# Eight more slots for expert loads, a branch moved, and new orders of work in a two-block transformer kernel

**Trace summary.** One profiled execution on the slowest core, in us unless ns is written; L12 is line 12 of the kernel. 1 busy time (PEld: TensorE's weight loads), 2 busy tenths in 40 slices (PEclk: granted clock), 3 DMA queues, 4 the chain that ended last, 5 costly groups with the idle time before them and its releaser, 6 DMA issues.

```text
span 2168.6 us, 34957 instructions
## 1 busy us (share of the span) xinstructions
PE 1707.3 (79%) x14842; PEld 1206.9 (56%) x14842; DVE 811.3 (37%) x1636; ACT 638.3 (29%) x1183; POOL 36.0 (2%) x62
## 2 busy tenths in 40 slices
PE   7967766777667876777677764988999788789997
PEld 7944333333337754333333332858998677479995
DVE  5853111111115444211111114675555555845554
ACT  4331000000013441100000002464444444644443
POOL 0000000000000000000000000010000100100000
PEclk9878889888987897887888897989999887989999
DMA  7246999999994323999999996544555542235550
GB/s 275 96 165 277 418 419 419 419 419 419 419 418 182 114 97 141 418 419 418 419 418 419 419 418 270 211 106 159 182 194 175 140 156 86 40 127 194 181 188 25
DMA packets 85123, 568.04 MB, mean 262 GB/s; under 512 B 9675, under 2 KB 14027, under 8 KB 18363
## 3 DMA queue, kind: packets, MB, share of 16 engines
q1 hardware_dynamic: 79888, 549.63, 64.2%
q0 software_dynamic: 4400, 14.55, 2.7%
q10 hardware_dynamic: 668, 1.49, 0.2%
HBM read 564.54 MB, written 1.10 MB: 261 GB/s over the span
## 4 chain that ended last, share of the span: by engine, by line
PE 45%; DMA 38%; DVE 9%; ACT 5%; issue 2%; POOL 0%; ACTq 0%; SPq 0%; DVEq 0%; POOLq 0%
DMA ring<-in_expert_w_up 14%; DMA ring<-in_expert_w_down 13%; PE ps L408 11%; DMA arena<-in_expert_w_down 6%; PE ps L429 6%; PE ps L430 6%; PE ps L431 6%; PE ps L452 5%; PE ps L906 4%; DMA arena<-in_expert_w_up 3%; PE ps L474 1%; DVE arena L1613 1%; DMA ring<-in_odd_w_qk 1%; DMA ring<-in_w_in_ab 1%; PE ps L890 1%
## 5 line engine op out<-in xcount | busy, mean ns | idle before, releaser
L363 DVE TENSOR_TENSOR wlo<-ring,whi 128x1024 fp32r<-128x1024 f32 x272 | 330.9, 1225 | 331.6 <-ACT whi L357 331.3
L906 PE MATMUL ps<-ring,arena 128*32 128x256 f32 x4096 | 303.1, 422 | 165.3 <-DMA ring<-in_expert_w_up 100.6
L357 ACT ACTIVATE whi<-ring 128x1024 fp32r<-128x1024 f32 x272 | 286.4, 1058 | 380.8 <-PE ps L431 203.4
L429 PE MATMUL ps<-XHL,wlo 128*128 128x256 f32 x1024 | 295.1, 288 | 22.4 <-DVE arena L1957 8.0
L906 PEld LDWEIGHTS ps<-ring,arena 128*32 128x32 f32 x4096 | 125.0, 118 | 316.1 <-DMA ring<-in_expert_w_up 142.1
L430 PE MATMUL ps<-XHL,whi 128*128 128x256 f32 x1024 | 293.2, 286 | 0.0
L431 PE MATMUL ps<-XHL,whi 128*128 128x256 f32 x1024 | 293.0, 286 | 0.0
L1260 DVE COPY arena<-ps 128x256 f32<-128x256 f32 x64 | 27.2, 424 | 512.1 <-PE ps L906 512.1
L429 PEld LDWEIGHTS ps<-XHL,wlo 128*128 128x128 f32 x1024 | 200.3, 196 | 25.5 <-issue 14.4
L430 PEld LDWEIGHTS ps<-XHL,whi 128*128 128x128 f32 x1024 | 200.3, 196 | 0.8
L431 PEld LDWEIGHTS ps<-XHL,whi 128*128 128x128 f32 x1024 | 200.0, 195 | 0.0
(11 more groups left out here) (317 smaller groups left out, 1963.1 us busy)
## 6 DMA issues: line engine op xcount, KB each, us to landing
ring<-in_expert_w_up SPq DMA_DIRECT2D x192, 1024.0 KB, 20.6
ring<-in_expert_w_down SPq DMA_DIRECT2D x64, 1024.0 KB, 21.3
arena<-in_expert_w_up SPq DMA_DIRECT2D x44, 1024.0 KB, 20.5
arena<-in_expert_w_down SPq DMA_DIRECT2D x42, 1024.0 KB, 21.3
R<-in_expert_w_down SPq DMA_DIRECT2D x22, 1024.0 KB, 21.0
ring<-in_w_ffn_gate SPq DMA_DIRECT2D x22, 1024.0 KB, 4.8
ring<-in_w_ffn_up SPq DMA_DIRECT2D x22, 1024.0 KB, 4.8
ring<-in_w_ffn_down SPq DMA_DIRECT2D x22, 1024.0 KB, 4.9
```

The source lines that it names most:

```text
L357: act.activation(hi, src, ACT.Copy).then_inc(*w_hi.up(k))
L363: dve.tensor_tensor(lo, src, hi.bitcast(F32), ALU.subtract).then_inc(*w_lo.up(k))
L429: pe.matmul(o, wl[:, c, cs_], XH[:, x, :], start=(x == 0), stop=False)
L906: m = pe.matmul(dst[WIN * j:WIN * j + WIN, :], x, w[:, 256 * j:256 * j + 256], start=first, stop=last)
```

**Old kernel.**

| | us |
|---|---|
| median of 3 runs | 2172.13 |
| the profiled execution | 2170.39, its span 2168.6 |
| TensorE busy | 1707.3 (79%) |
| VectorE busy | 811.3 (37%) |
| ScalarE busy | 638.3 (29%) |
| chain that ended last | PE 45%, DMA 38%, DVE 9%, ACT 5%, issue 2% |

**Reference program.**

```python
# convolution mixer: a three-tap path and a 31-tap path that is normalised over its channels
ya = b * conv3(c * v)
yb = silu(layer_norm(conv31(val * sigmoid(gate))))
# experts: the top two of the chosen group, weighted
for e in range(32):
    y[rows_of(e)] += w[rows_of(e), e] * (silu(x @ up_gate[e]) * (x @ up_value[e])) @ down[e]
# stick attention: z = scores, masked; a later key's softplus is summed over what stands between
a = exp(z - suffix_sum(softplus(z)));  o = a @ V
# softmax attention: row maximum taken away, exponential, sum, normalised
s = q @ k.T * scale + bias;  p = exp(s - max(s)) / sum(exp(s - max(s)))
```

**Change tried.**

1. Eight more slots exist for the loads of each expert stage: four over `whi` and `wlo`, two over `arena_r`, two over `XHL`. Each is filled once per stage, after the last use of what lies there, and isn't reused in the stage.
2. The conditional block for left-over rows stands after round 16 of 33 on all engines, not at the end.
3. The convolution's VectorE takes its taps and the mean ahead of the copies of bias tables; TensorE makes half of the 60 small table products after the sum; the first transfers of constants are issued by GpSimd, and ScalarE loads its table at the start.
4. In stick attention, rounds run in another order: scores ahead of softplus, the output at the end of a round.
5. In the softmax, one pass adds the bias and takes the row limit (on the negated scores), for each of the two halves; two passes with a maximum are gone.

```diff
+        xhl_slots = once_free("xhl_slots", 2)      # over XHL
+        w_slots = once_free("w_slots", 4)          # over whi, wlo
+        product_slots = once_free("product_slots", 2)   # over arena_r
...
-                    last_use[i] = (n - 0.5 if i == IN_R else n - 4.5, ("borrowed", L))
+                    order = n - 4.5 if i < IN_R else n - 0.7 if IN_W <= i < IN_XHL else n - 0.6 if i == IN_R else n - 0.5
+                    last_use[i] = (order, ("borrowed", L))
             i = min((i for i in last_use if i < NRING or n in expert), key=lambda i: last_use[i][0])
             slot_of.append(i)
             in_slot_before.append(last_use[i][1])
             last_use[i] = (n, n)
+            if i >= IN_W:
+                filled_once[L, i] = n
+                del last_use[i]
...
@@ sync_program
-                    if i == IN_R:
+                    if i >= IN_XHL:
+                        sp.wait_ge(*mm_done[(m[1], "logits"), "both"])
+                    elif i >= IN_W:
+                        sp.wait_ge(*mm_done["piece", segment_ends[m[1]] - 1])
+                    elif i == IN_R:
...
@@ moe_pe, and likewise in moe_act and moe_dve
                 if 2 <= n <= NE:
                     scatter(n - 2)
-            mm_done.mark((L, "main"))
-            pe.wait_ge(*vec_done[L, "overflow"])
-            o = ov[L]
-            with pe.If(some(pe)):
...
+                if n == OVERFLOW_AFTER:
+                    overflow()
             scatter(NE - 1)
...
@@ conv_pe
-            for tt in range(NT):
+            def compressed_bias(tt):
                 for c in range(NCMP):
...
+            compressed_bias(0)
             pe.wait_ge(*params_in["params"])
             pe.wait_ge(*rest_in["consts"])
             conv_sums(pe, ("conv", "sum"), cv_gc, 4, [...])
+            compressed_bias(1).then_inc(*mm_done.up(("bias", 2)))
             conv_sums(pe, ("conv", "squares"), cv_sq, 5, [...])
...
@@ scalar_program, pool_program
-            begin_act(act)
+            act.preload_act_table_set("sigmoid_and_others")
+            begin_pool(pool)
...
@@ stick_dve: order in a round n
-    o_lo(n - 4); log a(n - 3); softplus(n - 1); z(n)
+    log a(n - 3); z(n); softplus(n - 1); o_lo(n - 5)
@@ stick_act: order in a round n
-    o_hi(n - 4); exp a(n - 3); log(n)
+    exp a(n - 3); log(n); o_hi(n - 4)
@@ stick_pe: order in a round n
-    weigh(n - 4); attend(n - 3); score(n)
+    attend(n - 3); score(n); weigh(n - 4)
...
@@ Softmax.dve
-                        dve.tensor_tensor(scr, ps[n % 4][:, 0:384], self.bias(n)[:, ::-1], ALU.add)
+                        for tile, part_ in ((1, slice(0, S)), (0, slice(S, 384))):
+                            dve.tensor_tensor_reduce(scr[:, part_], ps[n % 4][:, part_], self.bias(n)[:, ::-1][:, part_], -1.0, BIG, ALU.add, ALU.min,
+                                                     mx_[:, tile:tile + 1])
                         if n >= 2:
                             inverse(n - 2)
-                        dve.wait_ge(*vec_done[name, "biased", n])
-                        dve.tensor_reduce(mx_[:, 1:2], scr[:, 0:S], AX.X, ALU.max, negate=True)
-                        if n >= 2:
                             scale(n - 2, 0)
-                        dve.tensor_reduce(mx_[:, 0:1], scr[:, S:384], AX.X, ALU.max, negate=True)
-                        if n >= 2:
                             scale(n - 2, 1)
```

More of the change, by code:

```diff
@@ L42 @@
 NB = 4
+OVERFLOW_AFTER = 16
 PC = 1024
@@ L185, in sb, with once_free @@
             return ctx.enter_context(nc.sbuf_tensor(name, shape, dt))
+        def once_free(name, n):
+            return nc.alloc_sbuf_tensor_at(name, [P, n, RW], F32, offset=nc.sbuf_base - 4 * n * RW)
         signals = []
@@ L231, in bass_two_blocks_kernel @@
                  + [arena[:, a:a + RW] for a in (SPARE_AT, SPARE_AT + RW)]
-                 + [R.rearrange("p a b -> p (a b)")])
-        IN_R = NRING + 2
+                 + [R.rearrange("p a b -> p (a b)")]
+                 + [w_slots[:, i, :] for i in range(4)] + [product_slots[:, i, :] for i in range(2)] + [xhl_slots[:, i, :] for i in range(2)])
+        IN_ARENA, IN_R, IN_W, IN_PRODUCT, IN_XHL = NRING, NRING + 2, NRING + 3, NRING + 7, NRING + 9
         ring_in = [signal(f"ring_in{i}") for i in range(len(slots))]
@@ L276, in moe_loads @@
                     blocks(I["expert_w_up"][layer, e], 0, 4, split=False, list_=expert)
+                if e == OVERFLOW_AFTER + 1:
+                    overflow_at[len(loads)] = layer
                 if e:
@@ L285, in plan_loads @@
             moe_loads(0)
-            overflow_at[len(loads) + NB // 2] = 0
             blocks(I["odd_w_qk"], 0, 8)
@@ L290, in plan_loads @@
             moe_loads(1)
-            overflow_at[len(loads) + NB // 2] = 1
             for i in range(DEPTH):
@@ L317, in bass_two_blocks_kernel @@
         whole_of = {"k": whole[0], "v": whole[1]}
-        slot_of, in_slot_before = [], []
+        slot_of, in_slot_before, filled_once = [], [], {}
         last_use = {i: (-NRING + i, None) for i in range(NRING)}
@@ L356, in split_hi @@
                     act.wait_ge(*mm_done["piece", k - NB])
+                for L in range(2):
+                    if k == segment_ends[L]:
+                        for i in range(IN_W, IN_PRODUCT):
+                            act.wait_ge(*mm_done["used", filled_once[L, i]])
                 act.activation(hi, src, ACT.Copy).then_inc(*w_hi.up(k))
@@ L615, in begin_sync, with begin_pool @@
             sp.dma_start(cw[:], I["conv_taps"]).then_inc(*taps_in.landed("taps"))
[L617 to L622, removed]
+        def begin_pool(pool):
+            pool.wait_ge(*ident_in["ident"])
+            pool.dma_start(cst[:, P:], I["consts"][:, P:]).then_inc(*rest_in.landed("consts"))
+            pool.dma_start(hg[:], I["head_gains"]).then_inc(*params_in.landed())
+            pool.dma_start(rwt, I["router_w"].rearrange("p l c n -> p (l c) n")).then_inc(*params_in.landed())
+            pool.dma_start(rbt[:].rearrange("p l n -> p (l n)"), I["router_b"].rearrange("l n -> (l n)").partition_broadcast(P)).then_inc(
                 *params_in.landed("params"))
-            act.wait_ge(*vec_done["rel ones"])
-            act.dma_start(rel[0:32, :], I["rel_bias_2"]).then_inc(*tables_in.landed())
-            act.dma_start(tables, I["bias_tables"]).then_inc(*tables_in.landed("tables"))
+            pool.wait_ge(*vec_done["rel ones"])
+            pool.dma_start(rel[0:32, :], I["rel_bias_2"]).then_inc(*tables_in.landed())
+            pool.dma_start(tables, I["bias_tables"]).then_inc(*tables_in.landed("tables"))
         def begin_dve(dve):
@@ L652, in conv_pe @@
             transposed_pe(pe, "conv", X, [[[x_in["x"], ident_in["ident"]], []], [[], []]])
-            stage_begins(pe, mm_done, "conv")
+            pe.wait_ge(*vec_done["conv", "x"])
             def diagonals(k0, k1):
@@ L681, in conv_pe @@
                     m = pe.matmul(ps[2][:, (tt * NCMP + c) * NH:(tt * NCMP + c) * NH + NH], tables[:, at:at + P], rel[:, :], start=True, stop=True)
-            m.then_inc(*mm_done.up(("bias", 2)))
+                return m
+            compressed_bias(0)
             pe.wait_ge(*params_in["params"])
@@ L730, in conv_act @@
             act.activation(rwhl[:, :, 0:36], rwt, ACT.Copy).then_inc(*act_done.up("router hi"))
+            act.wait_ge(*vec_done["conv", "centred"])
+            act.activation(cv_sq, cv_gc, ACT.Square).then_inc(*act_done.up(("conv", "sq")))
             act.wait_ge(*vec_done["conv", "ya"])
             act.activation(cv_yh[:, 0:4, :], cv_ya, ACT.Copy).then_inc(*act_done.up(("conv", "ya hi")))
-            act.wait_ge(*vec_done["conv", "centred"])
-            act.activation(cv_sq, cv_gc, ACT.Square).then_inc(*act_done.up(("conv", "sq")))
+            take_act(act, 1)
             act.wait_ge(*vec_done["conv", "var"])
@@ L741, in conv_act @@
             act.activation(cv_yh[:, 4:8, :], cv_yb, ACT.Copy).then_inc(*act_done.up(("conv", "yb hi")))
-            take_act(act, 8)
+            take_act(act, 7)
         def conv_dve(dve):
             transposed_dve(dve, "conv")
-            stage_begins(dve, vec_done, "conv")
             dve.memset(cv_gp[:, :, 0:30], 0.0).then_inc(*vec_done.up())
@@ L789, in conv_dve @@
                 some_taps(5)
[L790 to L800, removed]
             some_taps(31)
@@ L820, in conv_dve @@
             dve.tensor_tensor(cv_gc, cv_gc, cv_mean.unsqueeze(1).to_broadcast([P, 4, S]), ALU.subtract).then_inc(*vec_done.up(("conv", "centred")))
+            dve.wait_ge(*vec_done["conv", "a", 3, 2])
+            dve.wait_ge(*act_done["conv", "b", 3])
+            dve.tensor_tensor(cv_ya, cv_ya, cv_ab, ALU.mult).then_inc(*vec_done.up(("conv", "ya")))
+            for a in range(2):
+                dve.wait_ge(*mm_done["bias", a])
+                if a == 0:
+                    dve.wait_ge(*mm_done["conv", "diag", 30])
```

(139 more changed lines are left out.)

15 lines of the change are left out of this document (1 added, 14 removed).

**Effect.** Faster: a run takes 4.5% less time than it did.

The changed kernel took 2077.09 us (median of 4 runs, 2070.9 to 2080.06) against 2171.48 us (4 runs): a ratio of 0.9554, 95% interval 0.9534 to 0.9574.

What follows compares the result with a forecast made beforehand. The prediction took transfers to set the pace in the experts' two stages. Its terms, 18 + 7 + 8 + 10 + 10 + 1 = 54 us, gave 2118 us, likely between 2085 and 2145.

Steps and rivals of the forecast that it cites:

- The direction: Whole kernel: faster, chance 0.94; within 0.2%, chance 0.02; slower, chance 0.04.
- the slots: Expert layers: eight loads moved ahead are worth 20 us at most; about 9 us per layer stay, 18 in all.
- stick attention: Stick attention's rounds: scores ahead of VectorE's wait for the logarithm give 1 us in each of ten rounds, 10 us.
- the softmax: Softmax rounds: one pass fewer, ScalarE close behind, gives 0.2 us in 48 rounds, 10 us.
- the start: Kernel start: the early table load gives 1 us.
- the dry stretch: Expert layers: once-used slots free near 28 and 34 us, the queue lasts 20, some 11 us of transfers lost.
- Block at the layer's end: Expert layers' end: left-over check holds the last scatter back 6.04 us; moving it gives 3.5 us per layer, 7 in all.
- The feared case: Softmax's fused pass 1.5 us slower per round in 48 rounds, expert slots' gain lost: about 2208 us; slower, chance 0.04.
- Convolution: Convolution: half of 60 table products and the copies behind them leave the path to the mean, 8 us.

**Why the kernel became faster, and why the forecast was too small.**

**The main cause.** No single part brings the 94 us (2171.48 to 2077.09 us). The largest is the eight more slots for expert weights: with them taken away alone the kernel took 2110.9 us, so they are worth 33.8 us. Next come the order of stick attention (its rounds became 22.9 us shorter), the fused softmax pass (19.9 us: with the three passes back the kernel took 2096.94 us), the conditional block moved to mid-layer (with it back at the end 2084.88 us, 7.8 us more, 5.9 us by the traces), and, by the traces alone, the convolution's order (7.7 us) and the start (4.7 us). The direction was right throughout. Four of six terms were too small: the slots (18 us forecast), stick attention (10), the softmax (10) and the start (1).

**Slots: the mechanism was right, a count was wrong.** The prediction said that the expert layers are bound by transfers, that eight loads of 2.50 us moved ahead are worth 20 us a layer at most, and that slots which are used only once let the queue run dry afterwards. All three hold. But it sized the dry stretch at 11 us a layer, by the count that TensorE had used eight loads in the 15.75 us from 178.01 to 193.76, 2 us each. The chain that ended last does show the expert products (L906) of eight there, 16 to a load: 32 at 178.01 and these.

```profile
184.34 1.73 PE ps L906 x32
...
190.11 3.59 PE ps L906 x64
```

But a chain leaves out what nobody on it waited for. TensorE's timeline of the same stretch has two loads more, those in the arena:

```profile
180.59 1.93 PE L906 MATMUL ps<-arena 128*32 128x256 f32 x32
```

So ten loads were used, 1.58 us each; after the change the first ten took 15.7 us as well. By the prediction's own sum that rate gives slots back 22 and 27 us after the first, not 28 and 34, and loses some 4 us a layer instead of 11 (an estimate from these rows). Measured were 21.4 and 26.4 us, and transfers worth 3.8 us were lost in the first layer. With the eight slots alone taken away the layers took 18.3 and 15.9 us more, not 9 each. With only four of them the layers gained 10.5 and 10.0 us, all that four transfers are worth.

**Block at the layer's end: right within the noise.** The prediction gave 3.5 us a layer. With the block at the end VectorE waits 3.52 us for the last scatter; with it mid-layer it doesn't wait, and the layers are 2.2 and 3.7 us shorter, where the second layer scatters by 2.3 us between kernels that have the same layers. TensorE's pause moves to mid-layer (5.6 us), under a queue of eight loads or 20 us. The Trainium skill, in "Runtime: NRT & Kernel Launch", section "Instruction fetch mechanics", says that a taken branch to a place outside the fetched window has to fetch its target before it goes on. The traces agree in that every skipped block costs TensorE a pause of 5.6 to 6.1 us; no run here tells the fetch from the reading of the flag.

**Stick attention: one wait of two.** The prediction took VectorE's softplus, which waited 2.72 us for ScalarE's logarithm, as what held the scores up, and gave 1 us in ten rounds. It put the output's move to the end of the round at nothing. But its row comes from the first rounds. In the steady rounds of the kernel before softplus didn't wait; the low half of the output, first in VectorE's round, waited for ScalarE's copy of the high half, which stood behind that same logarithm. These two rows of the timeline of VectorE before are one round apart:

```profile
765.56 0.42 DVE L1454 TENSOR_TENSOR arena_r<-ps,arena_r 128x256 fp32r<-128x256 f32 x1 [2.99 <-ACT arena_r L1419]
...
771.69 0.42 DVE L1454 TENSOR_TENSOR arena_r<-ps,arena_r 128x256 fp32r<-128x256 f32 x1 [2.98 <-ACT arena_r L1419]
```

The round took 6.13 us: 3.1 us of VectorE's passes, then 3.0 us in which it waited for ScalarE's logarithm and copy. After the change it takes 3.5 us, and ScalarE's passes follow one another without a wait. With the output alone at the head of the round again a round took 5.3 us and the stage 14.4 us more (the kernel 19.5); with softplus alone ahead of the scores again a round took 4.6 us and the stage 9.3 us more (the kernel 12.8). So the term that was forecast came, and the larger one beside it was left out. The summed waits of the stretch would have told: 19.6 us in 7 waits for the output copy, 7.2 us in 3 for softplus.

**Softmax: ScalarE was not close behind.** The prediction let only 0.2 us per head come through, because ScalarE would soon hold the rounds up. In the rounds of the stage with 32 heads ScalarE had in fact stood idle 22.0 us, in 24 waits, for VectorE's wider maximum; after the change it waits 8.1 us in 9 for the fused pass. Per head VectorE's passes of 0.55 + 0.41 + 0.28 us became two fused ones, through in 0.55 us. VectorE came to the next head every 1.71 us before and every 1.41 us after, and that 0.3 us reached the end: the rounds became 4.9 us shorter over 16 heads and 8.4 us over 32. Another 5 us came behind the second stage's rounds and was in no term: TensorE's granted clock stood at 0.50 there before and at 1.00 after, 84 products took 19.4 us instead of 21.0, and with the three passes back alone the clock was low again (0.55, 20.9 us). The feared case, a fused pass at a fraction of the speed, is out: 256 columns take 0.42 us, as long as the maximum alone did.

**Start: a term read too narrowly.** The prediction counted 1 us for a table loaded early. Before the change ScalarE issued six transfers between 6.20 and 9.20 us and only then loaded its table, 1.28 us. Transposed inputs waited for both. With the transfers on GpSimd and the table loaded at 0.74 us, TensorE's first product of the convolution starts at 12.57 instead of 16.28 us. The Trainium skill, in "ScalarE: Activation LUTs", section "What ACT_TABLE_LOAD costs", has about 1283 ns for the load itself, which agrees. Of the 3.7 us, ScalarE's first copy starts 3.2 us earlier (7.37 instead of 10.53): 1.3 us for the load, about 1.9 for the issuing of transfers. The other 0.5 us goes with a wait at the convolution's start that the changed kernel no longer has (1.22 us of ScalarE, for VectorE, ahead of its first split). No run undoes these apart.

**Convolution: right by the traces.** The prediction took half of the 60 table products and the copies behind them off the path to the mean and forecast 8 us; 7.7 came. No run undid it alone.

**What to carry to other kernels.**

In a stage bound by transfers, look for buffers that lie idle when it starts: each one filled ahead is worth its transfer time, even if it's used once, as long as the buffers that are given back return before the queue runs dry. For that rate, count the loads in the engine's whole timeline, not along the chain that ended last, which leaves out work that nobody on it waited for. Where engines alternate in rounds, put first in each engine's round what the other engine needs, and last what waits for it; sum the waits of a steady stretch to see all that has to move, since one wait left over can keep 41 to 63% of the loss, as here. Small instructions ahead of an engine's first work, its issued transfers among them, delay it like work.

**What the runs showed of the hardware that was not expected.**

The fused pass with a limit costs as much as a single maximum over the same columns: 0.42 us for 256, 0.29 us for 128, and the read of its accumulator, 0.08 us in the trace, overlaps the next pass. ScalarE's issue of one transfer kept it about 0.5 us (six between 6.20 and 9.20 us). A pause of 5.6 us on TensorE, and of 5.4 us on VectorE, left the DMA share at 1.01 under the loads already issued: TensorE then used eight, 20 us of transfers, before it waited for one again. Behind the softmax rounds with 32 heads TensorE's granted clock was 0.75 to 1.00 in the six kernels with the fused pass, and 0.50 and 0.55 in the two with three passes. Before the change it fell between 1890 and 1895 us; from 1885 to 1895 TensorE was busy 3.2 and 3.1 of every 5 us. At the same place after the change (1800 to 1810) it was busy 4.5 and 3.9 of every 5, and the clock stayed at 1.00. No run tells what sets it.
